# Causal mask moved into the exponent's bound, first inverse on odd columns, scaled transposes and first conv taps moved from VectorE to ScalarE

## Chip, cores and metric
One Trainium2 chip, all 8 of its cores, one launch. The metric is the device time of the slowest core in microseconds. Engines are named as in the profile: PE is TensorE, DVE is VectorE, ACT is ScalarE, POOL is GpSimd, SP is SyncE, whose queue issues the loads.

## What is computed
One decoder layer over 512 tokens of width 2048. Cut to the branch that the change touches:

```python
def causal_depthwise_conv(x, w):            # width 4, per channel
    y = xp[:, 0:seq, :] * w[0]
    for j in range(1, width):
        y = y + xp[:, j:j + seq, :] * w[j]
    return y

qkv = silu(causal_depthwise_conv(qkv, conv_w)); q, k = l2_normalize(q), l2_normalize(k)
g = cumsum(g); diff = g[i] - g[j]
decay = where(causal, exp(where(causal, diff, 0.0)), 0.0)
lower = where(strict, (k_beta @ k.T) * decay, 0.0)
t_inv = inverse(eye + lower)
u = t_inv @ v_beta;  w = t_inv @ (k_beta * exp(g));  k_dec = k * exp(g_last - g)
# scan over chunks:
v_new = u - w @ state;  out = q_dec @ state + qk @ v_new
state = state * exp(g_last) + k_dec.T @ v_new
```

Beside it run a gated linear recurrence (RG-LRU), gates, two branch projections, an output projection and an MLP with 8192 hidden channels.

## The kernel before
Every core computes the last 64 of "its" tokens. Core n gets the input shifted so that its tokens end at column 512. k, v (gated DeltaNet) and x (recurrence) are needed for all 512 columns, in tiles of 128 channels ("wide" tiles k0 to k7, v0 to v7, x0 to x7). Everything else is needed for the own 64 tokens alone ("own" tiles, 512 output channels at once: y, z, q, g, then l and d, the branch projections, o, and u and w of the MLP).

**Weights.** All weights stream in pieces of 128x1024 fp32. SP issues the loads in the order of use. For each piece ACT writes w_hi, the value rounded to fp32r (L963), and DVE writes w_lo, the rest (L1228). PE multiplies with both: three products per block in a wide tile (L735), two in an own tile (L752). There are 4 buffers of the split, so the split of piece n waits until PE has finished piece n - 4. All engines walk the same list of ticks; at the first tick of piece n, ACT and DVE first split piece n + 3 and then do the jobs of the tick. Once the last x tile is through, 14 more load buffers open, and from about 710 us the loads run without a break.

**Order of work.** A planner on the host (`build_schedule`) puts jobs at ticks. A job is a step of one of these chains, with offsets in a unit of planned time from the end of its tile:
- `conv` for each k and v tile: step 0 takes the tile from PSUM, times rstd, into xpad_t (DVE, L1320) and frees the bank; steps 0 to 3 are the four taps into y_t (DVE, L1235 for the first, L1237 for the others); step 4 tanh (ACT, L1011), step 5 s = (tanh + 1) * y (DVE, L1332). For k tiles the norm follows: square (ACT, L1019), column sums on PE (L884), root (ACT, L1025), reciprocal (DVE, L1337), broadcast on PE (L892), product (DVE, L1342), which frees the small bank B_N by the semaphore norm_free. The offsets stand in `CONV_AT`.
- `lru` for each x tile: ten steps, with tanh, exp and root on ACT (L1063 to L1075), the scan on DVE (L1407).
- `invert` and `apply`, 13 and 5 steps, for 8 units: 2 groups of 4 heads times 4 chunks of 128 tokens. Units 3 and 7 are the last chunk of a group, and the only ones whose outputs are kept. Their steps are spread over the segments of the weight stream by the list `STEPS`.
- `fold` adds the two halves of an own tile, and `norm`, `decay`, `qnorm` and `gated` are done once or twice.

**The steps of `invert`, unit u:** step 0, DVE makes g_j - g_i, clamps it at 0 (L1433), ACT takes exp (L1081). Step 1, DVE multiplies with the causal mask (L1443) and beta. Step 2, PE makes k k^T, DVE multiplies it with the coefficient (L1452) to lt and builds the first inverse xts = I - lt * pairs (L1454, L1455), where `pairs` holds a one at (2i, 2i+1), so it is the exact inverse of the 2x2 blocks on the diagonal; then it transposes 32x32 blocks (L1456). Steps 3 to 12 double the block size five times: PE product (L761), DVE masks it into prod_e (L1462), PE product, DVE subtracts (L1472) and transposes (L1473). Between them, step 5: PE transposes v, step 6: DVE scales it by beta to rhs (L1482). Step 9: PE transposes k (in the last chunk it makes q k^T instead), step 10: DVE scales it by exp(g_last - g) to kd (L1491). Step 11 adds the state's part to rhs. ACT's part in `invert` is step 0 and one copy in step 3 (L1092). `apply` uses the inverse and rhs on PE, with two copies on ACT (L1098, L1101) and the subtraction and state update on DVE (L1509, L1514).

Jobs of a tick are done in the order of the list, `invert` and `apply` first. On each engine they wait for semaphores in that order; nothing behind a waiting instruction starts. The masks `causal`, `pairs` and `level` are built once by POOL at the start.

Of the kernel before, what the change touches and what calls it, by code (L numbers as in the profile page):

```python
# [30 lines left out]
P = 128  # L31
# [38 lines left out]
CONV_PARS = CONV * 3 * HEADS  # L70

# [38 lines left out]
CONV_AT = {"k": (0, 0.8, 1.8, 3.0, 4.6, 6.0, 7.4, 9.8, 11.5, 13.0, 14.5), "v": (0, 0.8, 1.8, 3.0, 4.6, 6.0, 7.4)}  # L110
# [208 lines left out]
def build_program(nc, x_t, w_stream, w_ab_in, ab_par_in, par_in, conv_par_in, token_mask_in, lru_w_a, lru_w_x, out):  # L319
    ctx = ExitStack()  # L320
    with ctx:
# [118 lines left out]
        kk_done, vt_done, kt_done, ks_done = sem("kk_done"), sem("vt_done"), sem("kt_done"), sem("ks_done")  # L440
        lt_ready, last_cleared, last_ready, xs_ready = sem("lt_ready"), sem("last_cleared"), sem("last_ready"), sem("xs_ready")
# [50 lines left out]
        def blocks(index):  # L492

            return slice(index * FB, (index + 1) * FB)

# [143 lines left out]
        def _(pool):  # L639
# [15 lines left out]
            chain.then(nc.gpsimd.memset(causal[:, :], 1.0))  # L655
            chain.then(nc.gpsimd.memset(pairs[:, :], 0.0))
            later = pairs[:, :].rearrange("p (b h) -> p b h", h=2)[:, :, 1]
            chain.then(nc.gpsimd.affine_select(out=later, in_=later, compare_op=ALU.not_equal, fill=1.0, base=0,
# [11 lines left out]
            nc.gpsimd.affine_select(out=causal[:, :], in_=causal[:, :], compare_op=ALU.is_ge, fill=0.0,  # L670
# [278 lines left out]
        def _(act):  # L949
# [57 lines left out]
            def conv(m, s):  # L1007
                i = CONV_TILES.index(m)
                if s == 4:
                    act.wait_ge(y_ready, i + 1)  # L1010
                    run(th_t[:, :], y_t[:, :], ACT.Tanh, scale=0.5).then_inc(th_ready, 1)  # L1011
# [65 lines left out]
            def invert(u, s):  # L1077
                last, sc = unit_of(u)[2], sc_of[:, u % 2]
                if s == 0:
# [3 lines left out]
                    if last:  # L1083
                        run(e_g[:, :, 0:TO], g_bc[:, :, P - TO:P], ACT.Exp).then_inc(exp_ready, 1)
                elif s == 3:

                    act.wait_ge(lt_ready, u + 1)
                    if u == 0:
                        act.wait_ge(last_cleared, 1)
                    else:  # L1090
                        act.wait_ge(lxr_done, u)
                    run(ltm_last[0:P // 2, :, P // 2:], lt[0:P // 2, :, P // 2:], ACT.Copy).then_inc(last_ready, 1)  # L1092
# [129 lines left out]
        def _(dve):  # L1222
# [89 lines left out]
            def conv(m, s):  # L1312
# [9 lines left out]
                if s < CONV:  # L1322
                    tap = taps(y_t[:, :], xpad_t[0], 0, T, col, (s,))
                    if s == CONV - 1:
                        tap.then_inc(y_ready, 1)
# [85 lines left out]
            def invert(u, s):  # L1411
                g, c, last = unit_of(u)
                xts, sc = xts_of[u % 2], sc_of[:, u % 2]
                if s == 0:
# [18 lines left out]
                    ts(decay[:, :, :], decay[:, :, :], 0.0, None, ALU.min).then_inc(diff_ready, 1)  # L1433
                elif s == 1:
# [8 lines left out]
                    chain.then(tt(decay[:, :, :], decay[:, :, :], all_heads(causal[:, :]), ALU.mult))  # L1443
# [4 lines left out]
                elif s == 2:  # L1448
# [5 lines left out]
                    chain.then(tt(xts[:, :, :], lt[:, :, :], all_heads(pairs[:, :]), ALU.mult))  # L1454
                    chain.then(tt(xts[:, :, :], all_heads(ident[:, :]), xts[:, :, :], ALU.subtract))  # L1455
# [21 lines left out]
                if s == 6:  # L1477

                    dve.wait_ge(vt_done, u + 1)
                    if u:  # L1480
                        dve.wait_ge(xr_done, u)
                    tt(rhs[:, :, :], bank4(B_XT), per_head(sc[:, 6, :]), ALU.mult).then_inc(vt_used, 1)  # L1482
                elif s == 10:
                    dve.wait_ge(kt_done, u + 1)
                    if last:
                        tt(attn[:, :, :], attn[:, :, :], bank4(B_XT, TO), ALU.mult).then_inc(kt_used, 1)
                    else:
                        if u:

                            dve.wait_ge(state_done, updates_before(u))  # L1490
                        tt(kd[:, :, :], bank4(B_XT), per_head(sc[:, 3, :]), ALU.mult).then_inc(kt_used, 1)  # L1491
# [214 lines left out]
```

## Time and profile before
| what | value |
|---|---|
| time, median of 3 runs | 1165.84 us (1164.23 to 1166.12) |
| time of the profiled execution | 1170.48 us |
| its span, slowest core (1) | 1168.5 us; cores 1154.8 to 1168.5 |
| PE busy | 1019.0 us (87%) |
| DVE busy | 896.6 us (77%), 1142 instructions |
| ACT busy | 692.8 us (59%), 842 instructions |
| DMA | 271.96 MB, mean 233 GB/s |
| chain that ended last | PE 34%, DMA 29%, DVE 22%, ACT 8% |

All times in the profile are microseconds unless they carry ns; start times are counted from the start of the span. Busy time is the sum of an engine's instructions without waits. A row of a timeline gives start, duration, engine, line, operation and tiles, and in brackets how long the engine stood idle before it and what ended that. A row of a group ends with "busy, mean ns of one | idle before". The granted clock (PEclk) is TensorE's, as a share of its full 2.4 GHz.

### The profile page before, as it was taken

To read this page: it belongs to the slowest core of one execution; us is meant where nothing else is said; L and a number is where in the kernel's file an instruction comes from. 1 tells how busy PE (TensorE), PEld (TensorE's weight loads), DVE (VectorE), ACT (ScalarE), POOL (GpSimd) and SP (SyncE) were. 2 spreads that over 40 slices of the span, in tenths; PEclk is the share of its full clock that TensorE was granted. 3 is DMA by queue.
4 is the path that set the end of the run, shared out by engine and by line. 5 is a ranking of instruction groups with operands and counts; after the bars stand their busy time and mean duration, and the time that the engine had idled before them with its cause. 6 is when DMAs were issued, how large, how long until landed. Compare 5 with 4: busy or idle time off the path is not lost.

```text
span 1168.5 us, 13141 instructions; the slowest of 8 cores (1154.8 to 1168.5 us)
## 1 busy us (share of the span) xinstructions
PE 1019.0 (87%) x4744; PEld 770.6 (66%) x4744; DVE 896.6 (77%) x1142; ACT 692.8 (59%) x842; POOL 16.1 (1%) x46
## 2 busy tenths in 40 slices
PE   4999899989999989889898698999978878777777
PEld 3776688877877778777776586576656555444455
DVE  4874878677687779878866668999877877777776
ACT  4763534443434366565535557889877776666664
POOL 2000000000000000000000000000000000000000
PEclk9999989989899899999978798999998998999998
DMA  9632758284737448675725797999999999999994
GB/s 262 192 113 65 219 164 224 84 198 116 218 100 209 134 126 217 172 213 157 182 78 151 238 341 249 334 343 339 336 341 333 339 340 333 337 341 338 335 336 165
DMA packets 70224, 271.96 MB, mean 233 GB/s; under 512 B 8688, under 2 KB 27248, under 8 KB 49168
## 3 DMA queue, kind: packets, MB, share of 16 engines
q1 hardware_dynamic: 68816, 266.86, 74.0%
q0 software_dynamic: 1344, 4.26, 0.9%
q8 instruction: 38, 0.62, 0.2%
q14 instruction: 26, 0.21, 0.1%
HBM read 266.31 MB, written 4.78 MB: 232 GB/s over the span
## 4 chain that ended last, share of the span: by engine, by line
PE 34%; DMA 29%; DVE 22%; ACT 8%; issue 6%; SPq 1%; DVEq 0%; ACTq 0%
DMA w_more<-w_stream_in 16%; PE ps L735 14%; DMA w_raw<-w_stream_in 14%; DVE w_lo L1228 9%; PE ps L752 7%; PE ps L761 6%; ACT w_hi L963 4%; DVE y_t L1237 2%; PE ps L922 2%; PE ps L755 1%; PE ps L848 1%; DVE s_t L1407 1%; SPq L591 0%; PE ps L892 0%; PE ps L909 0%
## 5 line engine op out<-in xcount | busy, mean ns | idle before, releaser
L1228 DVE TENSOR_TENSOR w_lo<-w_raw,w_hi 128x1024 fp32r<-128x1024 f32 x270 | 324.2, 1222 | 117.0 <-ACT w_hi L963 114.8
L963 ACT ACTIVATE w_hi<-w_raw 128x1024 fp32r<-128x1024 f32 x270 | 277.4, 1052 | 183.7 <-PE ps L752 71.9
L1228 DVE TENSOR_TENSOR w_lo<-w_more,w_hi 128x1024 fp32r<-128x1024 f32 x210 | 248.8, 1221 | 57.0 <-ACT w_hi L963 56.3
L963 ACT ACTIVATE w_hi<-w_more 128x1024 fp32r<-128x1024 f32 x210 | 214.4, 1054 | 72.7 <-DMA w_more<-w_stream_in 53.3
L735 PE MATMUL ps<-act_hi,w_hi 128*128 128x512 f32 x384 | 170.0, 443 | 17.9 <-DVE w_lo L1228 14.3
L735 PE MATMUL ps<-act_hi,w_lo 128*128 128x512 f32 x384 | 158.8, 414 | 0.0
L735 PE MATMUL ps<-act_lo,w_hi 128*128 128x512 f32 x384 | 158.7, 413 | 0.0
L752 PE MATMUL ps<-w_hi,u_s 128*128 128x512 f32 x256 | 115.2, 450 | 37.9 <-DVE w_lo L1228 37.7
L752 PE MATMUL ps<-w_hi,own_s 128*128 128x512 f32 x288 | 128.2, 445 | 11.3 <-DVE w_lo L1228 9.3
L752 PE MATMUL ps<-w_hi,h_s 128*128 128x512 f32 x256 | 112.7, 440 | 14.2 <-DVE w_lo L1228 14.1
L752 PE MATMUL ps<-w_lo,own_s 128*128 128x512 f32 x288 | 117.8, 409 | 0.0
L752 PEld LDWEIGHTS ps<-w_hi,u_s 128*128 128x128 f32 x256 | 49.6, 194 | 86.2 <-DVE w_lo L1228 78.9
L752 PE MATMUL ps<-w_lo,u_s 128*128 128x512 f32 x256 | 103.5, 404 | 0.0
L752 PE MATMUL ps<-w_lo,h_s 128*128 128x512 f32 x256 | 103.4, 404 | 0.0
L735 PEld LDWEIGHTS ps<-act_hi,w_hi 128*128 128x128 f32 x384 | 77.1, 201 | 38.0 <-issue 15.6
L735 PEld LDWEIGHTS ps<-act_lo,w_hi 128*128 128x128 f32 x384 | 77.0, 200 | 18.0 <-issue 2.9
L735 PEld LDWEIGHTS ps<-act_hi,w_lo 128*128 128x128 f32 x384 | 76.3, 199 | 18.7
L752 PEld LDWEIGHTS ps<-w_hi,h_s 128*128 128x128 f32 x256 | 50.0, 195 | 49.8 <-DVE w_lo L1228 41.6
L752 PEld LDWEIGHTS ps<-w_hi,own_s 128*128 128x128 f32 x288 | 57.0, 198 | 36.3 <-DVE w_lo L1228 21.1
L922 PE MATMUL ps<-fold,own_sum 128*128 128x64 f32 x368 | 54.5, 293 | 15.8 <-ACT own_sum L1126 10.5
L922 PEld LDWEIGHTS ps<-fold,own_sum 128*128 128x128 f32 x368 | 50.5, 206 | 25.5 <-ACT own_sum L1126 15.3
L752 PEld LDWEIGHTS ps<-w_lo,own_s 128*128 128x128 f32 x288 | 57.0, 198 | 14.5 <-issue 1.4
(273 smaller groups left out, 1236.8 us busy)
## 6 DMA issues: line engine op xcount, KB each, us to landing
w_more<-w_stream_in SPq DMA_DIRECT2D x105, 1024.0 KB, 9.3
w_raw<-w_stream_in SPq DMA_DIRECT2D x158, 512.0 KB, 7.2
w_raw<-w_stream_in SPq DMA_DIRECT2D x56, 1024.0 KB, 9.3
kv_scratch<-s_t POOLq DMA_DIRECT2D x16, 256.0 KB, 3.3
x_raw<-x_t_in SPq DMA_DIRECT2D x3, 1024.0 KB, 15.2
g_bc<-gb_scratch SPq DMA_DIRECT2D x8, 256.0 KB, 7.8
b_bc<-gb_scratch SPq DMA_DIRECT2D x8, 256.0 KB, 11.4
ks<-kv_scratch SPq DMA_DIRECT2D x8, 256.0 KB, 3.1
```

The lines of the kernel that those rows point to most:

```text
L735: mm = nc.tensor.matmul(ps[:, bank, :], wt[:, n % SPLIT, w], a[:, k, :], start=first and kk == 0 and i == 0, stop=last and kk == WIDE_K - ...
L752: mm = nc.tensor.matmul(ps[:, bank, :], a[:, k0, :, :].rearrange("p s t -> p (s t)"), w, start=first and i == 0, stop=last and i == 1)
L755: mm = nc.tensor.matmul(ps[0:2 * NB, B_N, :], bef_s[:, k0, :, :].rearrange("p s t -> p (s t)"), w, start=first and i == 0, stop=last and i ...
L761: mm = nc.tensor.matmul(out4[:, h, :], lhs[:, h, :], rhs[:, h], start=True, stop=True)
L848: mm = nc.tensor.matmul(ps[0:2 * HEADS, B_N, :], wt[:, w], a[:, k, :], start=k == 0 and j == 0, stop=k == KT - 1 and j == 2)
L922: mm = nc.tensor.matmul(ps[:, bank, f * width + n0:(f + 1) * width], own_sum[:, i % 2, f * P:(f + 1) * P], fold[:, :], start=True, stop=True)
L963: run(w_hi[:, n % SPLIT, :], raw(n), ACT.Copy).then_inc(w_hi_ready, 1)
L1228: tt(w_lo[:, n % SPLIT, :], raw(n), w_hi[:, n % SPLIT, :].bitcast(F32), ALU.subtract)\
L1237: tap = stt(out=y, in0=padded[:, at + j:at + j + n], scalar=weight(j), in1=y if j else bias, op0=ALU.mult, op1=ALU.add)
L1407: chain.then(nc.vector.tensor_tensor_scan(tla[:, :], decayed, thi[:, :], 0.0, ALU.mult, ALU.add))
```

## The change
Four edits; the diff below is cut to their core.
- The clamp `min(diff, 0)` becomes `min(diff, causal)`, where causal now holds 0 where a token may be seen and -1000 where not; exp then gives 0 there, and the multiplication with the mask goes.
- The first inverse is built on odd columns only (pairs now holds -1); the even columns, always those of the identity, are copied in by ACT in step 1, with the semaphore xts_even_ready.
- The scalings of the transposed v (step 6) and k (step 10, not in the last chunk) move to ACT, as one instruction per head.
- The first tap of each k and v tile moves to ACT, in its step 0. It waits for bank_free (DVE's xpad) and, after the first tile, for s_ready of the tile before; DVE's second tap waits for it (tap_ready). In `CONV_AT` the second to fourth step move from 0.8, 1.8, 3.0 to 1.8, 2.6, 3.4. In the plan that this gives, steps 1 and 2 of the first k tiles fall on one tick, and step 3 of k4 to k7 falls one tick later, behind the next split.

The hunks are, in this order: the offsets; ACT's `conv`; ACT's `invert`; DVE's `conv`; DVE's `invert`, steps 0, 1, 2, 6 and 10.

```diff
-CONV_AT = {"k": (0, 0.8, 1.8, 3.0, 4.6, 6.0, 7.4, 9.8, 11.5, 13.0, 14.5), "v": (0, 0.8, 1.8, 3.0, 4.6, 6.0, 7.4)}
+CONV_AT = {"k": (0, 1.8, 2.6, 3.4, 4.6, 6.0, 7.4, 9.8, 11.5, 13.0, 14.5), "v": (0, 1.8, 2.6, 3.4, 4.6, 6.0, 7.4)}
...
             def conv(m, s):
                 i = CONV_TILES.index(m)
+                kind, head, bank, uses, _ = TILES[m]
+                if s == 0:
+                    first = "qkv".index(kind) * HEADS + head
+                    act.wait_ge(bank_free[bank], uses + 1)
+                    if i == 0:
+                        act.wait_ge(conv_par_loaded, 16)
+                    else:
+                        act.wait_ge(s_ready, i)
+                    run(y_t[:, :], xpad_t[0][:, 0:T], ACT.Copy, scale=conv_par[:, first:first + 1]).then_inc(tap_ready, 1)
...
+                elif s == 1:
+                    if u >= 2:
+                        act.wait_ge(vnew_done, u - 1)
+                    else:
+                        act.wait_ge(const_ready, 4)
+                    run(odd_of(xts_of[u % 2][:, :, :], 0), half_heads(odd(ident[:, :], 0)), ACT.Copy)\
+                        .then_inc(xts_even_ready, 1)
+                elif s == 6:
+                    act.wait_ge(vt_done, u + 1)
+                    if u:
+                        act.wait_ge(xr_done, u)
+                    for h in range(GH):
+                        inst = run(rhs[:, h, :], bank4(B_XT)[:, h, :], ACT.Copy, scale=sc[:, 6, h:h + 1])
+                    inst.then_inc(vt_used, 1)
+                elif s == 10 and not last:
+                    act.wait_ge(kt_done, u + 1)
+                    if u:
+                        act.wait_ge(state_done, updates_before(u))
+                    for h in range(GH):
+                        inst = run(kd[:, h, :], bank4(B_XT)[:, h, :], ACT.Copy, scale=sc[:, 3, h:h + 1])
+                    inst.then_inc(kt_used, 1)
...
-                if s < CONV:
+                if s == 1:
+                    dve.wait_ge(tap_ready, i + 1)
+                if 1 <= s < CONV:
...
-                    ts(decay[:, :, :], decay[:, :, :], 0.0, None, ALU.min).then_inc(diff_ready, 1)
+                    tt(decay[:, :, :], decay[:, :, :], all_heads(causal[:, :]), ALU.min).then_inc(diff_ready, 1)
...
-                    chain.then(tt(decay[:, :, :], decay[:, :, :], all_heads(causal[:, :]), ALU.mult))
...
-                    chain.then(tt(xts[:, :, :], lt[:, :, :], all_heads(pairs[:, :]), ALU.mult))
-                    chain.then(tt(xts[:, :, :], all_heads(ident[:, :]), xts[:, :, :], ALU.subtract))
+                    xts_odd = odd_of(xts[:, :, :])
+                    if u >= 2:
+                        dve.wait_ge(vnew_done, u - 1)
+                    chain.then(tt(xts_odd, odd_of(lt[:, :, :]), half_heads(odd(pairs[:, :])), ALU.mult))
+                    chain.then(tt(xts_odd, xts_odd, half_heads(odd(ident[:, :])), ALU.add))
+                    dve.wait_ge(xts_even_ready, u + 1)
                     nc.vector.transpose(flat(xs), flat(xts)).then_inc(xs_ready, 1)
...
-                    tt(rhs[:, :, :], bank4(B_XT), per_head(sc[:, 6, :]), ALU.mult).then_inc(vt_used, 1)
...
-                        tt(kd[:, :, :], bank4(B_XT), per_head(sc[:, 3, :]), ALU.mult).then_inc(kt_used, 1)
```

## Rows read from the trace of the kernel before
**Rows 1.** Busy time by stretch (columns are in the first row).
```profile
core 1: us, PE busy (x) PEld busy (x) DVE busy (x) ACT busy (x) POOL busy (x), PEclk, DMA share, GB/s
...
60.00:420.00 360.00, 342.10 (x1762) 276.27 (x1761) 263.08 (x417) 157.45 (x199) 9.84 (x18) 0.95 0.55 151
420.00:710.00 290.00, 252.11 (x1311) 205.30 (x1310) 223.05 (x317) 161.48 (x198) 0.00 (x0) 0.92 0.66 191
710.00:1150.00 440.00, 370.51 (x1453) 247.01 (x1452) 362.00 (x343) 332.82 (x387) 0.00 (x0) 0.96 1.00 335
```

**Rows 2.** Timeline of PE, idle before and its releaser in brackets.
```profile
64.16 1.05 PE L884 MATMUL ps<-ones,th_t 128*128 128x1 f32 x8 [1.63 <-ACT th_t L1019]
...
191.65 1.05 PE L884 MATMUL ps<-ones,th_t 128*128 128x1 f32 x8 [1.10 <-ACT th_t L1019]
...
256.08 0.50 PE L735 MATMUL ps<-act_hi,w_hi 128*128 128x512 f32 x1 [1.15 <-DVE w_lo L1228]
...
429.94 1.37 PE L909 MATMUL ps<-y_t,w_gx 128*128 128x512 f32 x2 [3.54 <-ACTq L1065]
...
474.01 1.10 PE L761 MATMUL ps<-prod_e,xts 128*128 128x64 f32 x8 [3.14 <-DVE prod_e L1462]
```

**Rows 3.** Who waited for whom, PE, 420 to 710 us.
```profile
PE ps L761 <- DVE prod_e L1462: 17.5, 9, 7.4
```

**Rows 4.** The chain that ended last: start us, us, what.
```profile
65.21 4.44 PE ps L735 x12
...
70.55 2.80 PE ps L735 x12
```

**Rows 5.** Groups of DVE by form, whole span.
```profile
L1472 DVE TENSOR_TENSOR decay<-decay,ps 128x256 f32<-128x256 f32 x32 | 13.4, 419 | 18.4 <-PE ps L761 18.1
...
L1235 DVE TENSOR_SCALAR y_t<-xpad_t,conv_par 128x512 f32<-128x512 f32 x16 | 7.8, 487 | 0.6
...
L1443 DVE TENSOR_TENSOR decay<-decay,causal 128x512 f32<-128x512 f32 x8 | 5.5, 692 | 0.3
L1454 DVE TENSOR_TENSOR xts<-lt,pairs 128x512 f32<-128x512 f32 x8 | 5.5, 692 | 0.3
...
L1482 DVE TENSOR_TENSOR rhs<-ps,sc 128x512 f32<-128x512 f32 x8 | 5.2, 653 | 0.0
...
L1433 DVE TENSOR_SCALAR decay<-decay 128x512 f32<-128x512 f32 x8 | 3.4, 427 | 0.3
```

**Rows 6.** Groups of ACT by form, whole span.
```profile
L1126 ACT ACTIVATE own_sum<-ps,r_col 128x512 f32<-128x512 f32 x30 | 20.3, 677 | 7.6 <-PE ps L752 3.7 <-PE ps L755 3.5 <-ACT th_t L1063 0.2
...
L1128 ACT ACTIVATE own_sum<-ps 128x512 f32<-128x512 f32 x16 | 9.4, 588 | 5.3 <-PE ps L752 5.2
...
L1171 ACT ACTIVATE u_s<-mix 128x256 fp32r<-128x256 f32 x16 | 6.4, 401 | 0.0
...
L1044 ACT ACTIVATE y_t<-token_mask,par 128x512 f32<-128x512 f32 x8 | 5.8, 721 | 18.7 <-DVE s_t L1400 18.7
...
L1003 ACT ACTIVATE gb_tok<-ps 128x128 f32<-128x128 f32 x1 | 0.3, 259 | 0.0
```

**Rows 7.** Timeline around the first conv tile, one row of DVE, two of ACT.
```profile
55.26 0.68 DVE L1320 TENSOR_TENSOR xpad_t<-ps,rstd 128x512 f32<-128x512 f32 x1
...
51.80 1.06 ACT L963 ACTIVATE w_hi<-w_raw 128x1024 fp32r<-128x1024 f32 x1 [0.17 <-ACT rstd L969]
...
63.48 0.63 ACT L1019 ACTIVATE th_t<-s_t 128x512 f32<-128x512 f32 x1 [1.79 <-DVE s_t L1332]
```

**Rows 8.** Timeline of ACT in unit 4.
```profile
460.86 0.69 ACT L1126 ACTIVATE own_sum<-ps,r_col 128x512 f32<-128x512 f32 x1 [0.19 <-ACT th_t L1063]
...
471.32 2.94 ACT L963 ACTIVATE w_hi<-w_raw 128x1024 fp32r<-128x1024 f32 x3
```

**Rows 9.** The chain that ended last, three VectorE rows of it.
```profile
269.84 0.65 DVE rhs L1482
...
600.13 0.65 DVE rhs L1482
...
649.41 0.70 DVE decay L1443
```

More of the change, by code:

```diff
@@ L70 @@
 CONV_PARS = CONV * 3 * HEADS
+MASKED = -1000.0
 HALF = 512
@@ L440, in build_program @@
         kk_done, vt_done, kt_done, ks_done = sem("kk_done"), sem("vt_done"), sem("kt_done"), sem("ks_done")
+        xts_even_ready, tap_ready = sem("xts_even_ready"), sem("tap_ready")
         lt_ready, last_cleared, last_ready, xs_ready = sem("lt_ready"), sem("last_cleared"), sem("last_ready"), sem("xs_ready")
@@ L494, in blocks, with odd, odd_of, half_heads @@
             return slice(index * FB, (index + 1) * FB)
+        def odd(mask, at=1):
+            return mask.rearrange("p (b two) -> p b two", two=2)[:, :, at]
+        def odd_of(tile3d, at=1):
+            return tile3d.rearrange("p h (b two) -> p h b two", two=2)[:, :, :, at]
+        def half_heads(mask):
+            return mask.unsqueeze(1).to_broadcast([P, GH, P // 2])
         def half_of(tile3d, n, odd=0):
@@ L654, in _ @@
                                     base=-NB, pattern=[[-1, NB]], channel_multiplier=1).then_inc(const_ready, 1)
-            chain.then(nc.gpsimd.memset(causal[:, :], 1.0))
+            chain.then(nc.gpsimd.memset(causal[:, :], 0.0))
             chain.then(nc.gpsimd.memset(pairs[:, :], 0.0))
-            later = pairs[:, :].rearrange("p (b h) -> p b h", h=2)[:, :, 1]
-            chain.then(nc.gpsimd.affine_select(out=later, in_=later, compare_op=ALU.not_equal, fill=1.0, base=0,
+            later = odd(pairs[:, :])
+            chain.then(nc.gpsimd.affine_select(out=later, in_=later, compare_op=ALU.not_equal, fill=-1.0, base=0,
                                                pattern=[[-2, P // 2]], channel_multiplier=1))
@@ L669, in _ @@
                     pattern=[[2 * s, P // (2 * s)], [0, s]], channel_multiplier=-1))
-            nc.gpsimd.affine_select(out=causal[:, :], in_=causal[:, :], compare_op=ALU.is_ge, fill=0.0,
+            nc.gpsimd.affine_select(out=causal[:, :], in_=causal[:, :], compare_op=ALU.is_ge, fill=MASKED,
                                     base=0, pattern=[[1, P]], channel_multiplier=-1).then_inc(masks_ready, 1)
@@ L1476, in invert @@
                         tt(part, part, compact(bank4(B_XT, P // 2), n), ALU.subtract).then_inc(x_ready, 1)
[L1477 to L1481, printed above, removed]
-                    tt(rhs[:, :, :], bank4(B_XT), per_head(sc[:, 6, :]), ALU.mult).then_inc(vt_used, 1)
-                elif s == 10:
-                    dve.wait_ge(kt_done, u + 1)
+                if s == 10:
                     if last:
+                        dve.wait_ge(kt_done, u + 1)
                         tt(attn[:, :, :], attn[:, :, :], bank4(B_XT, TO), ALU.mult).then_inc(kt_used, 1)
-                    else:
-                        if u:
-                            dve.wait_ge(state_done, updates_before(u))
-                        tt(kd[:, :, :], bank4(B_XT), per_head(sc[:, 3, :]), ALU.mult).then_inc(kt_used, 1)
                     if c == 0:
```

## The prediction
> **What bounds the kernel.** I read the windows first, to see which engine fills each stretch. From 710 to 1150 us the DMA engines are full (share 1.00) and the weight stream sets the pace; nothing of the change runs there, so it only starts that stretch earlier or later. Before it they are half idle (0.55 and 0.66) and TensorE is the fullest, but not full: it is busy 342.10 of 360 us and 252.11 of 290 us, so 18 and 38 us are waits [rows 1]. The change can move no more than these waits, and what it moves of them moves the end one for one. TensorE's timeline says where they are [rows 2]: short, each in front of one small matmul, ended by VectorE or ScalarE. The largest kind after 420 us is the wait for prod_e of the inversion, 17.5 us in 9 [rows 3]. Cores 0, 2, 5 and 7 show the same waits in the same places, to 0.1 us for most, so they come from the order of the work and can be costed singly. After a wait the clock sometimes stays down: behind the wait at 64.16 twelve wide matmuls take 4.44 us, a little later twelve take 2.80 [rows 4]. That 1.6 us comes or goes with a wait.
>
> **The change on VectorE.** Prices are from [rows 5]. The first tap goes: 16 x 0.487 = 7.8 us. The clamp of 0.427 becomes a full tensor_tensor; nearest is the mask pass on the same tiles, 0.692, so 8 x 0.265 = 2.1 us more. The mask pass goes: 8 x 0.692 = 5.5 us. The two passes that build the first inverse (L1454 and L1455, equal) go to every second column, 256 elements instead of 512. No row has a step of two columns; the lower bound is L1472, 256 elements in short strided runs, 0.419, the upper bound no gain, 0.692. I take 0.42, as the same halving is in that row: 16 x 0.27 = 4.4 us less. The scalings of rhs and kd go: 14 x 0.652 = 9.1 us. Net 24.7 us less of the 486 us of work between 60 and 710 us [rows 1].
>
> The Trainium skill (SBUF - State Buffer, section Door 1: The DMA port swizzle) says that SBUF is read in 16-byte lines, that two hits per line are needed for full speed, and that a crossing costs. A step of two fp32 columns has exactly two hits, so by that rule too 0.42 would hold; with one missed the passes would stay near 0.69. No run so far shows it.
>
> **The change on ScalarE.** Prices are from [rows 6]. A tap is the shape of the bias product, 0.721: 16 of them, 11.5 us. The even-column copy is 256 elements from SBUF, 0.401: 8, 3.2 us. The scaled transposes become 4 instructions each: a 128x128 read of PSUM takes 0.259, and a per-partition scale adds 0.677 - 0.588 = 0.09 (own_sum with and without), so 0.35 each. Between 4 x 0.26 = 1.04 and 4 x 0.35 = 1.40 per tile; successive ScalarE instructions overlap a little, so I take 1.15, against 0.65 that VectorE gives up. 14 tiles, 16 us. All of it adds some 31 us to an engine that is busy 157 of 360 and 161 of 290 us [rows 1]; as a share it fits, and only its place in the queue counts.
>
> The Trainium skill (ScalarE: Activation LUTs, section Rules for kernel authors) says to put multiplications and additions on VectorE rather than ScalarE. Its section What ACT_TABLE_LOAD costs gives 186 ns plus 0.833 ns per element plus about 93 ns for a per-partition operand; by that the four scalings would be an estimated 1.26 us and not 1.15, which moves the sum by 0.1 us. This rule speaks against the moves, and the slower rival below is what it would mean here.
>
> **New waits.** ScalarE's queue is in order and holds the weight splits (w_hi) that VectorE and then TensorE need. A tap in it waits for VectorE's xpad of that tile; behind it stand the next split and the next jobs. The splits run three pieces ahead of TensorE, which mostly hides 1.5 us. Place by place:
> 1. **k0 and k1.** Now the split w_hi starts at 51.80 while VectorE computes rstd; xpad of k0 starts at 55.26 and takes 0.68 [rows 7]. With the tap ahead of it the split starts at about 56.6, VectorE's w_lo (before the remaining taps) ends about 1.2 us later than now, and so y_t. Then the tap of k1 stands ahead of k0's square, which now starts at 63.48 [rows 7]: it must wait for k1's xpad and then take 0.72, 1.3 us more. The wait of 1.63 at 64.16 [rows 2] becomes about 4: **+2.4**.
> 2. **k4**, ahead of the wait at 191.65. The tap again holds back two splits, and the third tap is moved behind a w_lo, while VectorE saves the mask pass, a tap and half of two passes: **+0.9**.
> 3. **Unit 1**, the waits up to 256.08 (1.15, and 0.5 just before). VectorE is the chain: mask pass gone, two passes halved, 1.2 us, and the tap's 0.5 less the dearer clamp: **-1.4**.
> 4. **Unit 4**, the wait of 3.54 at 429.94. The dearer clamp (0.27) and the even-column copy (0.33 net of overlap) are both ahead of the tanh that frees the bank: **+0.6**.
> 5. **Unit 4's rhs**, the wait of 3.14 at 474.01. ScalarE runs without a gap from own_sum at 460.86 to the splits at 471.32 [rows 8]. The four scalings go in ahead of own_sum: **+1.1**.
> 6. **rhs on the chain.** At 269.84 and 600.13 [rows 9] VectorE's 0.65 stands ahead of a wait of TensorE and ScalarE is idle: 2 x 0.65, **-1.3**.
> 7. **Unit 7**, the chain from the mask pass at 649.41 [rows 9] on: 0.69 and 2 x 0.27, **-1.2**. It sets when the last recurrent head ends, and with it the start of the full DMA stretch.
> 8. The other waits (the other k and v tiles, qnorm, units 5 and 6) get -0.6 to +0.6 each; I find -0.2 together, with 1.5 either way.
> kd costs nothing: at its three late places ScalarE waits for TensorE anyway; without that cover each would cost 1.15. SP's and GpSimd's queues keep their instructions and order. Each bare number of microseconds here is in the rows named or a difference of them.
> Sum: 2.4 + 0.9 - 1.4 + 0.6 + 1.1 - 1.3 - 1.2 - 0.2 = **+0.9 us** on the profiled execution's 1170.5 us. The median of the three runs is 1165.84, 0.4% below that; the same 0.9 gives **1166.7 us**. About 0.2% (2.3 us) is what a measurement of this kernel can tell from no change.
>
> **Rivals.**
> - **Relief of VectorE pays** (0.28). From 420 to 710 us VectorE is busy 223 us and ends most waits of TensorE. Per unit it loses 0.69 - 0.27 + 0.54 + 0.65 + 0.65 = 2.3 us; for five units 11 us. If half of it meets a wait, as the 38 us of waits allow, and the taps hide, it is -5.5: 1160.3. For it: the prod_e waits [rows 3]. Against: at 429.94 and 474.01 VectorE itself waits for ScalarE's split.
> - **ScalarE's queue becomes the bound** (0.22). Place: the stretches of units 4 to 7 where a recurrent head's tanh, exp and root and a gate's tanh share ScalarE with the unit. There the even-column copy (0.33) and the four scalings (1.15) delay the next split. If all four units pay, 4 x 1.5 = 6 us instead of the 1.7 in the sum, +5: 1171.0. It decides from the point where ScalarE has no idle time between the scalings and the next split. For it: [rows 8]. Against: elsewhere ScalarE sits waiting for TensorE. This is the page's rule as a mechanism here.
> - **The halves are not halves** (0.08). If step-two passes take 0.69, items 3 and 7 lose 0.5 each and 2 loses 0.5: +1.5, 1168.2.
> - **The forecast**, costs and gains cancel (0.42): 1163.5 to 1169.5, the width from item 8 and one clock drop of 1.6 us more or less, for instance behind the longer wait of item 2.
>
> **Range and chances.** 1160.0 to 1171.5 takes in the centres of all cases. Faster: the first rival and a little of the forecast's lower end, 0.30. Slower: the second, half of the third, and the forecast's upper end, 0.33. Same: 0.37.
>
> **What would show it.** Right: the wait at 64 us near 4 us and ended by the square; the one at 474 near 4.3; those at 256 and 271 shorter; odd-column passes at 0.42 us; ScalarE busy some 31 us more, VectorE 25 less; the DMA-full stretch begins within 2 us of now. Wrong: the early waits unchanged (then the tap's handover is hidden), the prod_e waits clearly under 17.5 us in sum (relief), or new w_lo waits after 420 us (ScalarE).

## The result, and the profile after
| | before | after |
|---|---|---|
| time, median | 1165.58 us (4 runs, 1164.23 to 1166.12) | 1171.51 us (4 runs, 1169.51 to 1172.97) |
| profiled execution, its span | 1170.48 us, 1168.5 us | 1169.51 us, 1167.4 us (core 7) |
| ratio of the times | 1 | 1.0055, 95% interval 1.0040 to 1.0071 |

The change makes the kernel slower by 0.55%, 5.9 us. The forecast was 1166.7 us, range 1160.0 to 1171.5. The two profiled executions do not show this loss: the one of before lies 4.9 us above its own median. So where the time went is read from TensorE's waits and from stretches of the span, and what a part of the change is worth comes from timed runs.

Busy time by stretch, after (columns in the first row):
```profile
core 7: us, PE busy (x) PEld busy (x) DVE busy (x) ACT busy (x) POOL busy (x), PEclk, DMA share, GB/s
60.00:420.00 360.00, 336.14 (x1741) 271.56 (x1741) 245.69 (x388) 174.31 (x246) 9.83 (x18) 0.95 0.54 149
420.00:710.00 290.00, 252.59 (x1322) 206.14 (x1320) 216.25 (x307) 170.26 (x231) 0.00 (x0) 0.92 0.62 192
```
Against [rows 1]: VectorE lost 17.4 and 6.8 us, ScalarE gained 16.9 and 8.8. The work moved as planned, but TensorE of this core is not busy for 23.9 us up to 420 us, where core 1 had 17.9 before.

Groups of DVE by form, after (they answer [rows 5]):
```profile
L1522 DVE TENSOR_TENSOR decay<-decay,ps 128x256 f32<-128x256 f32 x32 | 13.4, 419 | 16.5 <-PE ps L773 16.2
...
L1480 DVE TENSOR_TENSOR decay<-decay,causal 128x512 f32<-128x512 f32 x8 | 5.5, 692 | 0.3
...
L1503 DVE TENSOR_TENSOR xts<-lt,pairs 128x256 f32<-128x256 f32 x8 | 3.4, 426 | 0.3
```
Groups of ACT by form, after (they answer [rows 6]):
```profile
L1029 ACT ACTIVATE y_t<-xpad_t,conv_par 128x512 f32<-128x512 f32 x16 | 11.6, 725 | 53.2 <-DVE xpad_t L1365 53.2
...
L1120 ACT ACTIVATE rhs<-ps,sc 128x128 f32<-128x128 f32 x32 | 9.1, 367 | 3.5 <-PE ps L805 3.1 <-ACT th_t L1084 0.3
L1128 ACT ACTIVATE kd<-ps,sc 128x128 f32<-128x128 f32 x24 | 6.8, 365 | 0.5 <-ACT s_t L1091 0.2 <-PE ps L815 0.2
...
L1112 ACT ACTIVATE xts<-ident 128x256 f32<-128x256 f32 x8 | 3.4, 427 | 0.5 <-ACT s_t L1091 0.4
```
The reader should first see that the prices were right (the tap 0.725 us, a tile of rhs 9.1 / 8 = 1.14 us, an odd-column pass 0.426 us), and then the number behind the bar in the first row of ACT. **ScalarE stands idle for 53.2 us ahead of the 16 taps, and VectorE's xpad ends it.** In all that time nothing behind the tap in ScalarE's queue starts, the weight splits included. The idle time is uneven: v2's tap has 13.75 us of it, the other fifteen 2.6 us each in the mean.
```profile
153.83 0.72 ACT L1029 ACTIVATE y_t<-xpad_t,conv_par 128x512 f32<-128x512 f32 x1 [13.75 <-DVE xpad_t L1365]
```

Timeline of ACT around the first two k tiles, after (start, duration, ..., idle before in brackets; [rows 7] is before):
```profile
54.60 0.72 ACT L1029 ACTIVATE y_t<-xpad_t,conv_par 128x512 f32<-128x512 f32 x1 [4.36 <-DVE xpad_t L1365]
55.23 1.04 ACT L975 ACTIVATE w_hi<-w_raw 128x1024 fp32r<-128x1024 f32 x1
...
63.95 0.72 ACT L1029 ACTIVATE y_t<-xpad_t,conv_par 128x512 f32<-128x512 f32 x1 [2.40 <-DVE xpad_t L1365]
64.58 0.61 ACT L1040 ACTIVATE th_t<-s_t 128x512 f32<-128x512 f32 x1
```
The square of k0 (L1040) could have run when VectorE had finished s_t, but k1's tap stands ahead of it. TensorE waits for the square. VectorE's part of the split around k0, before on core 1, then after:
```profile
56.50 1.23 DVE L1228 TENSOR_TENSOR w_lo<-w_raw,w_hi 128x1024 fp32r<-128x1024 f32 x1
```
```profile
56.38 1.23 DVE L1273 TENSOR_TENSOR w_lo<-w_raw,w_hi 128x1024 fp32r<-128x1024 f32 x1 [1.81 <-ACT w_hi L975]
```
Counted from the start of k0's xpad (55.26 before, 53.88 after), w_lo starts after 1.24 us in the kernel before and after 2.50 us in the changed one. The taps of k0 stand behind it in VectorE's queue, so y_t is late by the same 1.3 us.

Timeline of PE, after (against [rows 2]):
```profile
65.25 1.86 PE L896 MATMUL ps<-ones,th_t 128*128 128x1 f32 x8 [4.10 <-ACT th_t L1040]
...
99.89 1.16 PE L904 MATMUL ps<-ident,rs_t 128*128 128x128 f32 x8 [2.25 <-DVE rs_t L1384]
...
151.06 0.80 PE L764 MATMUL ps<-w_hi,own_s 128*128 128x512 f32 x1 [6.22 <-DVE w_lo L1273]
...
185.08 1.16 PE L773 MATMUL ps<-ks 128*128 128x128 f32 x8 [1.01 <-DMA vs<-kv_scratch]
197.83 1.05 PE L896 MATMUL ps<-ones,th_t 128*128 128x1 f32 x8 [0.94 <-ACT th_t L1040]
...
253.82 1.13 PE L773 MATMUL ps<-vnew,ltm_last 128*128 128x128 f32 x8 [2.38 <-ACT vnew L1143]
266.56 1.10 PE L773 MATMUL ps<-prod_e,xts 128*128 128x64 f32 x8 [0.89 <-DVE prod_e L1512]
...
433.09 2.07 PE L921 MATMUL ps<-y_t,w_gx 128*128 128x512 f32 x2 [4.11 <-ACTq L1086]
478.92 1.97 PE L773 MATMUL ps<-prod_e,xts 128*128 128x64 f32 x8 [4.13 <-DVE prod_e L1512]
```
The sum over the prod_e waits, 420 to 710 us (against [rows 3]):
```profile
PE ps L773 <- DVE prod_e L1512: 17.4, 8, 7.4
```
Two rows of before were not on my list of steps, the same wait at the root of k and what TensorE did behind it. From its timeline, then from its chain of waits:
```profile
97.03 1.16 PE L892 MATMUL ps<-ident,rs_t 128*128 128x128 f32 x8 [0.82 <-DVE rs_t L1337]
```
```profile
98.18 0.93 PE ps L752 x4
99.11 2.80 PE ps L735 x12
```
The chain after, at the same place:
```profile
97.43 1.07 ACT w_hi L975
...
98.52 1.22 DVE w_lo L1273
99.74 0.10 DVE rs_t L1384
...
99.89 1.16 PE ps L904 x8
101.04 1.44 PE ps L764 x4
102.48 3.84 PE ps L747 x12
```
The wait is 1.43 us longer, and the same 16 matmuls behind it take 5.28 us instead of 3.73: 1.55 us more. The granted clock (third number from the end of a row of windows) goes with it, before and then after:
```profile
98.00:101.00 3.00, 3.00 (x15) 2.46 (x14) 1.56 (x3) 2.25 (x2) 0.00 (x0) 1.00 0.00 0
```
```profile
101.00:104.00 3.00, 3.00 (x10) 2.28 (x9) 2.20 (x4) 2.26 (x2) 0.00 (x0) 0.54 0.00 0
```
0.54 is close to the lower of the two levels, 1.2 GHz. TensorE had stood idle for 2.25 us just before. This is core 7; the wait is 2.22 to 2.25 us on all eight cores of this execution, but the slower matmuls follow on cores 2, 3, 4 and 7 alone. On the other four they run as before. From core 0:
```profile
100.55 2.80 PE ps L747 x12
```

### The profile page after: what moved, and what is told of

It is laid out like the page before. It is cut to its first block, busy times and chain, and to the rows that moved or that the text cites. A ratio compares the mean times of both kernels' runs of the same rounds, so it can differ in the third digit from the quotient of the medians.

```text
span 1167.4 us, 13207 instructions; the slowest of 8 cores (1157.8 to 1167.4 us)
## 1 busy us (share of the span) xinstructions
PE 1014.2 (87%) x4744; PEld 767.4 (66%) x4744; DVE 874.2 (75%) x1104; ACT 719.7 (62%) x922; POOL 16.1 (1%) x46
## 4 chain that ended last, share of the span: by engine, by line
PE 37%; DMA 24%; DVE 21%; ACT 10%; issue 6%; SPq 1%; DVEq 0%; ACTq 0%
PE ps L747 14%; DMA w_more<-w_stream_in 14%; DMA w_raw<-w_stream_in 11%; DVE w_lo L1273 10%; PE ps L764 9%; PE ps L773 6%; ACT w_hi L975 5%; PE ps L934 2%; DVE y_t L1282 2%; PE ps L767 1%; PE ps L860 1%; DVE s_t L1454 1%; PE ps L904 1%; PE ps L921 1%; SPq L603 1%
## 5 line engine op out<-in xcount | busy, mean ns | idle before, releaser
L747 PEld LDWEIGHTS ps<-act_hi,w_hi 128*128 128x128 f32 x384 | 76.7, 200 | 36.2 <-issue 14.6
## 6 DMA issues: line engine op xcount, KB each, us to landing
b_bc<-gb_scratch SPq DMA_DIRECT2D x8, 256.0 KB, 11.1
```

The lines of the kernel that those rows point to most:

```text
L747: mm = nc.tensor.matmul(ps[:, bank, :], wt[:, n % SPLIT, w], a[:, k, :], start=first and kk == 0 and i == 0, stop=last and kk == WIDE_K - ...
```

## The experiments
The twelve kernels were timed in three batches (e1 to e4, e5 to e8, e9 to e12), each on one chip beside the kernel before; their ratios are to that. Medians are not compared between batches, as the one of before was 1166.39, 1168.15 and 1167.04 us in the three. The row "after" is a fourth comparison. Where I take the difference of two ratios, the interval beside it is worked out from both of theirs. For the traces I split the time at three instructions of ScalarE: the start of rstd (L969 before), of gb_tok (L1003) and of the copy to lru_s that ends the last recurrent part (L1216). Durations and TensorE's waits over 0.25 us, means of the eight cores of the one profiled execution:

| kernel | taps on ACT | ratio (95%) | rstd to gb_tok, of it waits | gb_tok to lru_s, of it waits |
|---|---|---|---|---|
| before | none | 1 | 103.5, 8.3 | 501.1, 35.0 |
| after | 16 | 1.0055 (1.0040 to 1.0071) | 110.1, 12.5 | 498.1, 37.2 |
| e1_no_taps | none | 0.9960 (0.9946 to 0.9974) | 103.0, 8.4 | 496.2, 33.7 |
| e2_taps_only | 16 | 1.0082 (1.0061 to 1.0103) | 110.5, 12.6 | 503.7, 39.0 |
| e3_k03_on_dve | 12 | 1.0005 (0.9992 to 1.0018) | 107.4, 10.4 | 497.9, 36.2 |
| e4_scalings_back | 16 | 1.0084 (1.0066 to 1.0101) | 110.8, 12.6 | 502.5, 37.2 |
| e5_tap_later | 16, later | 0.9961 (0.9942 to 0.9979) | 101.9, 7.8 | 501.1, 33.7 |
| e6_early_v_back | 10 | 0.9981 (0.9970 to 0.9992) | 104.2, 8.4 | 498.6, 36.0 |
| e7_mask_only | none | 1.0016 (0.9996 to 1.0035) | 102.9, 8.4 | 503.4, 35.9 |
| e8_u4_rhs_dve | none | 0.9936 (0.9923 to 0.9948) | 103.0, 8.4 | 494.5, 32.8 |
| e9_kd_only_act | none | 0.9982 (0.9952 to 1.0013) | 102.8, 8.6 | 497.1, 34.8 |
| e10_rhs_only_act | none | 0.9951 (0.9921 to 0.9981) | 103.0, 8.4 | 495.3, 33.1 |
| e11_later_taps_u4 | 16, later | 0.9935 (0.9899 to 0.9972) | 102.0, 7.6 | 497.2, 33.8 |
| e12_scalings_only | none | 0.9982 (0.9956 to 1.0009) | 102.9, 8.4 | 501.4, 35.8 |

Two cores of e5's profiled execution ran at a clock of 0.91, so its last column is high: without them it is 497.6 us and not 501.1.

### First: which part costs?
**e1_no_taps**: after, with the taps and `CONV_AT` of before.
```diff
+def act_tap(kind, index):
...
+    return False
...
-                if s == 0:
+                if s == 0 and act_tap(kind, head):
...
-                if 1 <= s < CONV:
+                if int(act_tap(kind, head)) <= s < CONV:
```


> The kernel after, with all first taps back on VectorE and the old offsets; mask, odd columns and scalings stay as changed. Theory T (the taps in ScalarE's queue cost about 6 us before 155 us of the span, the rest of the change gains about 3 us in the units): 1161.5 to 1164, so 2 to 4 us under the kernel before, and the wait near 64 us is 1.6 us again. Rival S (the scalings in ScalarE's queue cost the time): 1168 or more. Rival C (the time is lost to a lower clock that has no place): about 1169 to 1171.

**e2_taps_only**: before, with the taps and the new `CONV_AT` and nothing else.
```diff
+                if s == 0:
+                    first = "qkv".index(kind) * HEADS + head
...
+                if s == 1:
+                    dve.wait_ge(tap_ready, i + 1)
-                if s < CONV:
+                if 1 <= s < CONV:
```


> The kernel before, with only the first taps on ScalarE and the new offsets. Theory T: 1170 to 1173, 5 to 7 us over the kernel before, with the wait near 64 us at about 4 us and the one near 146 us at 6 us or more. Rival S: within 2 us of the kernel before.

**e3_k03_on_dve**: after, with the tap of k0 to k3 back on VectorE at the old offsets.
```diff
+    return not (kind == "k" and index < 4)
...
-                if s == 0:
+                if s == 0 and act_tap(kind, head):
```


> The kernel after, with the first tap of k0 to k3 alone back on VectorE at the old offsets; k4 to k7 and all v tiles keep it on ScalarE. If the loss is the handover of the first k tiles (waits near 64 and 97 us): 1165 to 1167.5. If all 16 taps cost alike, a quarter of 6 us comes back: 1170. If the taps of the other tiles gain: under 1164.

**e4_scalings_back**: after, with rhs and kd scaled by VectorE again.
```diff
-                    for h in range(GH):
-                        inst = run(rhs[:, h, :], bank4(B_XT)[:, h, :], ACT.Copy, scale=sc[:, 6, h:h + 1])
...
+                    tt(rhs[:, :, :], bank4(B_XT), per_head(sc[:, 6, :]), ALU.mult).then_inc(vt_used, 1)
```


> The kernel after, with the scalings of rhs and kd back on VectorE. Theory T: they were worth little either way (+1.1 at 474 us, -1.3 at 271 and 608 us), so 1170.5 to 1173. Rival S: 1165 to 1168.

The taps carry the whole loss, on either ground: alone they cost 0.82%, 9.6 us, and taking them out of the changed kernel gives back 1.0055 - 0.9960 = 0.95%, 11.1 us (8.7 to 13.5). Without them the change is a gain of 0.4%. The cost is more than I expected (about 6 us, and 5 to 7 for e2). e3, at 1166.6 us, fell where the handover of the first k tiles carries the loss. e4 went against both of its theories: the scalings are worth some 0.3%, 3.4 us (0.7 to 6.1), to the changed kernel, and not nothing.

TensorE's timeline of e1 at the places that got longer:
```profile
60.96 1.05 PE L904 MATMUL ps<-ones,th_t 128*128 128x1 f32 x8 [1.63 <-ACT th_t L1048]
...
92.78 1.16 PE L912 MATMUL ps<-ident,rs_t 128*128 128x128 f32 x8 [0.84 <-DVE rs_t L1392]
...
141.73 0.80 PE L772 MATMUL ps<-w_hi,own_s 128*128 128x512 f32 x1 [5.45 <-DVE w_lo L1281]
```
1.63, 0.84 and 5.45 us, as in the kernel before, for 4.10, 2.25 and 6.22. From rstd to gb_tok the taps cost 7.1 us (110.1 against 103.0): 4.1 us of it is waits, and 3.0 us TensorE took longer for the same work (waits under 0.25 us included).

### Second: why do the taps cost, and which?
**e5_tap_later**: after, all 16 taps still on ScalarE, but a step later, so that the next split stands ahead of the tap.
```diff
-CONV_AT = {"k": (0, 1.8, 2.6, 3.4,
+CONV_AT = {"k": (0, 0.8, 2.6, 3.4,
...
-                if s == 0:
+                if s == 1:
                     first = "qkv".index(kind) * HEADS + head
...
-                if s == 1:
+                if s == 2:
                     dve.wait_ge(tap_ready, i + 1)
-                if 1 <= s < CONV:
-                    tap = taps(y_t[:, :], xpad_t[0], 0, T, col, (s,))
+                if 2 <= s < CONV:
+                    tap = taps(y_t[:, :], xpad_t[0], 0, T, col, (1, 2) if s == 2 else (s,))
```


> The changed kernel with all 16 first taps still on ScalarE, but one step later (0.8 behind the tile's end instead of 0), so that they stand behind the next splits rather than ahead of them; VectorE does the second and third tap together at 2.6. Work on each engine as in the changed kernel (1171.5 us in its own comparison). Theory Q (the taps cost 9 to 11 us because a tap at the head of ScalarE's queue waits for VectorE's xpad and holds back the split behind it): the waits near 65, 100 and 150 us fall back by half or more, the wait for the kv scratch load near 183 us goes, and the time is 1162 to 1167 us. Theory W (the tap costs because y_t is complete later, whatever stands behind it in the queue): the third tap still ends no earlier than in the changed kernel, so the waits keep 4.1, 2.2 and 6.2 us and the time stays at 1169 to 1173 us.

It comes out at 0.9961, the same as with all taps on VectorE. Its group of taps on ACT, and PE's timeline:
```profile
L1029 ACT ACTIVATE y_t<-xpad_t,conv_par 128x512 f32<-128x512 f32 x16 | 11.5, 720 | 16.8 <-DVE xpad_t L1365 16.6 <-ACT rs_t L1046 0.2
```
```profile
60.86 1.05 PE L896 MATMUL ps<-ones,th_t 128*128 128x1 f32 x8 [1.10 <-ACT th_t L1040]
65.71 1.16 PE L904 MATMUL ps<-ident,rs_t 128*128 128x128 f32 x8 [0.90 <-DVE rs_t L1384]
...
93.36 1.16 PE L904 MATMUL ps<-ident,rs_t 128*128 128x128 f32 x8 [1.36 <-DVE rs_t L1384]
...
141.65 0.80 PE L764 MATMUL ps<-w_hi,own_s 128*128 128x512 f32 x1 [4.76 <-DVE w_lo L1273]
```
ScalarE does the same 11.5 us of taps, but idles 16.8 us ahead of them and not 53.2, and 10.28 of the 16.8 are again v2's tap. The three long early waits fall to 1.10, 1.36 and 4.76 us; a new one of 0.9 appears at 65.71. So **the work of the tap costs nothing that can be measured, its place does**: first in the queue, where it holds back what stands behind it. This is theory Q. Two things move at once here, the tap behind the split and k1's tap behind k0's square, and the run does not tell their shares. Nor are the new offsets of VectorE's taps the cause, as e5 keeps them (2.6 and 3.4) and the cost is gone. Theory W took y_t to be as late as before in this run; it is not (w_lo starts 0.72 us after the start of xpad, below), so the late y_t is a link of Q's chain and not a rival to it. The one part of Q that failed is the wait for the scratch load: it stays, 0.6 to 2.2 us on all eight cores.

ScalarE's queue around the first tile, e5, where the split at 49.02 now stands ahead of the tap and nothing waits behind it:
```profile
49.02 1.06 ACT L975 ACTIVATE w_hi<-w_raw 128x1024 fp32r<-128x1024 f32 x1 [0.17 <-ACT rstd L981]
53.21 0.73 ACT L1029 ACTIVATE y_t<-xpad_t,conv_par 128x512 f32<-128x512 f32 x1 [3.12 <-DVE xpad_t L1365]
...
60.18 0.63 ACT L1040 ACTIVATE th_t<-s_t 128x512 f32<-128x512 f32 x1 [1.80 <-DVE s_t L1379]
60.78 0.72 ACT L1029 ACTIVATE y_t<-xpad_t,conv_par 128x512 f32<-128x512 f32 x1
```
k0's square now comes ahead of k1's tap, as before the change. That the first wait is even shorter than before comes from VectorE, which goes from xpad (52.49) straight to w_lo, without a tap of 0.49 us between them:
```profile
53.21 1.23 DVE L1273 TENSOR_TENSOR w_lo<-w_raw,w_hi 128x1024 fp32r<-128x1024 f32 x1
```

**e6_early_v_back**: after, with the taps of k0 to k3 and of v0 and v1 on VectorE.
```diff
+    return not ((kind == "k" and index < 4) or (kind == "v" and index < 2))
```


> The changed kernel with the first taps of k0 to k3 and of v0 and v1 back on VectorE at their old places; the other ten stay on ScalarE. It stands between the kernel with k0 to k3 back (ratio 1.0005 to the kernel before) and the one with all 16 back (0.996). Theory P (the remaining cost of the taps sits at two places, v0 ahead of the wait at 97 us and v1 ahead of the wait at 146 us, and in what they push: the kv scratch load and the clock behind them): the waits read 0.8 and 5.4 us, no wait for the kv scratch load near 181 us, and the ratio is 0.996 to 0.998, some 1162 to 1163 us. Theory L (the cost is spread over the other taps, k4 to k7 and v2 to v7): ratio 0.9995 to 1.001, 1165 to 1167 us.

With e3 and e1 it gives a ladder, each step a difference of two ratios times 1166 us: k0 to k3 cost 5.8 us (1.0055 to 1.0005), v0 and v1 2.8 us (to 0.9981), the other ten 2.4 us together (to 0.9960). Each step has an interval of 2.0 to 2.4 us either way. So most sits early, as theory P had it, and the other ten are not free, though their share is hardly clear of noise. The waits are 0.83 and 5.43 us as before (in e3, with v0 and v1 on ScalarE, they are 2.04 and 6.21); the one for the scratch load is not gone:
```profile
181.34 2.08 PE L781 MATMUL ps<-ks 128*128 128x128 f32 x8 [2.86 <-DMA vs<-kv_scratch]
```
Over 0.25 us it shows on 2 of 8 cores of the kernel before and on all 8 of every kernel that has taps of v2 and v3 on ScalarE, wherever in the queue they stand; without them on 2 to 3 cores of each. By the code the load follows the store of the group's last head, which follows y_t; that this order is the cause I only argue, no run isolates it. This part of the taps' cost is not cured by the later place.

### Third: the parts that gain
**e7_mask_only**: before, with the mask in the exponent's bound alone.
```diff
-            chain.then(nc.gpsimd.memset(causal[:, :], 1.0))
+            chain.then(nc.gpsimd.memset(causal[:, :], 0.0))
...
-                    ts(decay[:, :, :], decay[:, :, :], 0.0, None, ALU.min).then_inc(diff_ready, 1)
+                    tt(decay[:, :, :], decay[:, :, :], all_heads(causal[:, :]), ALU.min).then_inc(diff_ready, 1)
...
-                    chain.then(tt(decay[:, :, :], decay[:, :, :], all_heads(causal[:, :]), ALU.mult))
```


> The kernel before with one part of the change: the mask goes into the bound of the exponent, so a 0.69 us pass per unit goes and the clamp gets 0.27 us dearer; all else on its old engine. Theory M (VectorE's time counts only where it is the chain, units 1 and 7): -0.4 us at each of the two, +0.3 us ahead of unit 4's wait at 430 us, together -0.5 us, ratio 0.9985 to 1.0005. Theory V (VectorE's time counts in each unit from 420 us on): 8 x 0.42 = 3.4 us less, ratio 0.997.

No gain: 1.0016, from 0.9996 to 1.0035. 3.4 us of VectorE's work are gone and the time doesn't fall, so theory V is out. Theory M's band (to 1.0005) lies at the lower end of the interval. The wait at unit 4 (3.54 us before) reads 3.77 to 3.81 on the eight cores, about the dearer clamp's 0.27 us.

**e8_u4_rhs_dve**: e1 with the scaling of unit 4's rhs back on VectorE.
```diff
-                elif s == 6:
+                elif s == 6 and u != 4:
...
+                if s == 6 and u == 4:
+                    tt(rhs[:, :, :], bank4(B_XT), per_head(sc[:, 6, :]), ALU.mult).then_inc(vt_used, 1)
```


> The changed kernel with all first taps back on VectorE (ratio 0.996) and in addition the scaling of unit 4's rhs back on VectorE; the other six rhs and the seven kd scalings stay on ScalarE. Theory S4 (those four ScalarE instructions stand ahead of own_sum and make the wait at 474 us one us longer): the wait goes from 4.1 back to 3.1 us and the time is 1 us less than without taps, ratio 0.995. Rival (the clock after that wait decides, not the wait itself): the time is the same as without taps or up to 1 us more, ratio 0.996 to 0.997, with TensorE's granted clock behind 474 us lower in the records.

The wait that was 4.15 us in e1 is down to what it was in the kernel before:
```profile
465.72 1.97 PE L781 MATMUL ps<-prod_e,xts 128*128 128x64 f32 x8 [3.12 <-DVE prod_e L1520]
```
Step 5 of the prediction is confirmed with its size, 1.0 us. The time fell by more, from 0.9960 to 0.9936, 2.8 us with an interval of 2.2 either way, so the rival, by which it would not fall, is not borne out. What stood in ScalarE's queue there, in the changed kernel ([rows 8] is before):
```profile
464.74 1.14 ACT L1120 ACTIVATE rhs<-ps,sc 128x128 f32<-128x128 f32 x4 [0.17 <-ACT th_t L1084]
465.75 0.71 ACT L1171 ACTIVATE own_sum<-ps,r_col 128x512 f32<-128x512 f32 x1
```

**e9_kd_only_act**, **e10_rhs_only_act**: e1 with rhs, or kd, back on VectorE; **e12_scalings_only**: before, with both scalings on ScalarE. (There are 8 scalings of rhs and 6 of kd; the expectations of e8 and e9 count them wrongly.)
```diff
-                    for h in range(GH):
-                        inst = run(rhs[:, h, :], bank4(B_XT)[:, h, :], ACT.Copy, scale=sc[:, 6, h:h + 1])
...
-                    for h in range(GH):
-                        inst = run(kd[:, h, :], bank4(B_XT)[:, h, :], ACT.Copy, scale=sc[:, 3, h:h + 1])
```


> The changed kernel without the taps (ratio 0.996 to the kernel before) and with the seven scalings of rhs back on VectorE: of the scalings only the six or seven of kd stay on ScalarE. Theory K (kd gives the gain of the scalings: it stands on VectorE between the splits and the next unit's first passes, while rhs on ScalarE costs one us at unit 4): the wait at 465 to 474 us is back at 3.1 us and the ratio is 0.993 to 0.9955. Theory R (rhs gives it, as it is on the chain of the inversion at 270 and 600 us): those waits go back from 1.5 to 2.1 and from 2.2 to 2.8 us and the ratio is 0.998 to 1.0005.

> The changed kernel without the taps and with the scalings of kd back on VectorE: only rhs stays on ScalarE. Theory R (rhs gives the gain of some 4 us): ratio 0.996 to 0.9975, with the waits at 262 and 596 us at 1.5 and 2.2 us as without the taps. Theory K (kd gives it): ratio 0.999 to 1.001, and the long and low-clock stretches from 320 to 420 us come back.

> The kernel before with one part of the change: rhs and kd are scaled on ScalarE, in four instructions each; mask, first inverse and taps as before. Theory A (the scalings gain by themselves what putting them back cost the changed kernel, 4.4 us): ratio 0.995 to 0.9975. Theory B (they gain only together with the shorter chain of mask and first inverse; my prediction costed them at about 0: +1.1 at unit 4, -1.3 at units 1 and 6): ratio 0.999 to 1.001.

The intervals of this batch are about 0.3% either way, so e9 and e10 cannot be told apart, and e12 (0.9982) lies between its two theories. Their waits are clear: with rhs on ScalarE the waits at 271 and 608 us [rows 9] are 1.46 and 2.23 us, without it 2.06 and 2.83: 0.6 us each, step 6 of the prediction. A third wait, for prod_e near 337 us (2.21 before), follows on most cores: 2.20 in e9, 1.63 in e10 and e12. Theory K's band for e10 (0.999 to 1.001) lies above the interval, so rhs has some part in the gain; how much is not shown.

**e11_later_taps_u4**: e5 with unit 4's rhs on VectorE.
```diff
-                elif s == 6:
+                elif s == 6 and u != 4:
```


> The changed kernel with the first taps on ScalarE but one step later (that kernel alone: ratio 0.9961, waits 1.1, 1.4 and 4.8 us near 62, 95 and 142 us) and with unit 4's rhs back on VectorE (that alone, on the kernel without taps: 0.9936 against 0.996). If the two add, as they touch different waits: early waits as with the later taps, the wait near 465 us 3.1 instead of 4.1 us, ratio 0.991 to 0.9945, 1156 to 1160 us. Rival (the later taps' gain before 150 us is given back from 150 to 650 us, where that kernel took 501 us and the kernel without taps 496 us, and unit 4 does not change that): ratio 0.995 to 0.997.

0.9935, where the two edits add, and it ties with e8. The interval takes in e5's 0.9961 too, so that they add is likely and not shown; the waits are as expected (1.11, 1.38, 4.76 us, and 3.12 at unit 4). Both kernels are faster than before and after. e8 has the narrower interval and is the simpler: it has no tap on ScalarE, and no run shows that the taps earn anything there even in their better place.

## Why the prediction was wrong
**The step that failed is the price of the taps.** It stood in steps 1 and 2 of the new waits, +3.3 us with what VectorE gets back, and in the sentence "The splits run three pieces ahead of TensorE, which mostly hides 1.5 us". The taps cost 9.6 us (e2, 7.1 to 12.0) to 11.1 us (after against e1): about three times the forecast, as each holds back what stands behind it in ScalarE's queue. The rest of the sum, steps 3 to 8, was forecast at -2.4 us and measured at -4.7 us with an interval from -6.3 to -3.0 (e1). Point by point:

1. **k0 and k1**: the wait was forecast at about 4 us and is 4.10. Right in mechanism, place and size. But I stopped there: k0 to k3 together cost 5.8 us (e3), of which this is 2.5.
2. **k4, at 191.65**: forecast +0.9. The wait itself went from 1.10 to 0.94, but 13 us ahead of it the wait for the scratch load is new (point 5). Together the two take 2.05 us in the mean of the eight cores, for 1.00 before. So the size came out, by a wait that I had not named: that is luck.
3. **The tiles that I did not list.** v0 holds back the split, and with it the root of k, and the wait at 97 us goes from 0.82 to 2.25; at 146 us it goes from 5.43 to 6.22. Both are back with the taps of v0 and v1 on VectorE (e6); that the second is v1's I take from the order of the tiles. I had put all of these into step 8 at -0.2 us. The assumption behind it was a holdup of 1.5 us per tap. Leaving out v2, the taps show 2.6 us of idle ScalarE and 0.7 us of work each: that is 3.4 us. The rows of before held this number already: from the end of rstd's root to xpad ScalarE would have to stand still for over 4 us (51.6 to 55.9) [rows 7], and I used it only for k0.
4. **The clock.** I allowed one drop of 1.6 us more or less. 3.0 of the 7.1 us up to gb_tok are TensorE's longer running time, in part behind the wait at 97 us: slower matmuls follow it on none of the eight cores before, and on four of them after.
5. **The scratch load** of the first group became a wait of 0.8 to 2.7 us. I named SP's queue as unchanged, which was true, but its load now became ready later.
6. **Unit 4**: wait 430 forecast +0.6, measured 3.54 to 4.11; wait 474 forecast +1.1, measured 3.14 to 4.13. Right. What step 4 left out is that the three later waits of its kind (L909 before) grow too, from 1.81, 1.28 and 2.75 us to 2.02, 1.55 and 3.00; e7, which has only the dearer clamp, shows the same three at 2.10, 1.55 and 3.01.
7. **Units 1 and 6** (step 6): forecast -0.65 each, measured -0.6 each. Step 3 forecast 1.4 us less around 256 us: the waits of 0.50 and 1.15 there are gone in the changed kernel, but one of 2.38 at 253.82 stands where 1.41 did, and one of 0.89 for prod_e at 266.56 where core 1 had none. That is 3.27 us for 3.06, so nothing of the 1.4 was gained; in e1, without the taps, the same waits are 1.67, 0.99 and 0.95. Step 7, unit 7: the largest wait stays at 7.38, unchanged to 0.01 us, and no gain can be read from the waits around it.
8. **Work**: VectorE -24.7 us forecast, -24.2 measured from 60 to 710 us; ScalarE's parts are 11.6, 3.4, 9.1 and 6.8 us, 30.9 in sum, for 31 forecast. As successive instructions overlap, the engines' busy time over the whole span moves by less: VectorE from 896.6 to 874.2 us, ScalarE from 692.8 to 719.7.

The Trainium skill (SBUF - State Buffer, section Door 1: The DMA port swizzle) says that two hits in a 16-byte line are enough for full speed, and so spoke for 0.42 us with a step of two fp32 columns. The trace agrees: 0.426 us.

The Trainium skill (ScalarE: Activation LUTs, section Rules for kernel authors) speaks against putting multiplications on ScalarE. Here it held for the taps in their first place (e2, 1.0082), not in their later one (e5, 0.9961), and not for the scalings (e4 against after, 1.0084 against 1.0055). For the taps the place in the queue decided.

**The rivals.** "ScalarE's queue becomes the bound" had the right kind of mechanism, and its 1171.0 us is close to the measured 1171.51 by luck, as its place was wrong: I put it into units 4 to 7, where it costs 1.0 us at unit 4, and it is the queue of the k and v tiles before 160 us. "Relief of VectorE pays" describes the rest of the change: -4.7 us without the taps, for -5.5 forecast. Its reason was not confirmed, though: the sum of prod_e waits is 17.4 us for 17.5 (unit 4's rose by 1.0, the others fell by 1.1), and the mask's 3.4 us of relief bought nothing (e7). Of the 4.9 us by which e1 is shorter than before from gb_tok to lru_s, 1.3 are waits; the rest is TensorE's running time. "The halves are not halves" is out: a pass takes 0.426 us.

**Still open:** why the scalings gain 3.4 us. Putting them back leaves the waits of that stretch at 37.2 us in sum; the 4.4 us more that gb_tok to lru_s then takes are in TensorE's running time (465.3 against 460.9 us), at a mean granted clock of 0.945 against 0.954 from 160 to 660 us. That ratio of clocks would make 4.4 us of 461, so it is stretches at the lower clock, in one execution of each; what makes them fewer was not isolated, and the timed size has an interval of 2.7 us either way. How much of it is rhs and how much kd is open too (e9, e10).

## What to carry to other kernels
An instruction moved to another engine can cost, beside its duration, all the time that it stands at the head of the new queue waiting for its operand; the second number is the one to work out, for every place and not just the first, and putting the instruction behind what others need (e5) can take the cost away without moving the work. Read the engine's "idle before" of the new instruction first (53.2 us against 11.6 us of work here), and then see for each place whether something that others need stands behind it: v2's 13.75 us are part of that sum, and 10.28 of them are still there in e5, where the cost is gone. Relief of an engine buys nothing where it isn't the last to arrive, so undo a change part by part: a package that lost 0.55% held one part worth -0.4%.

## What I had not expected of the hardware
The same wait can be followed by slower matmuls on one core and not on the next. At the wait near 97 us, 0.8 us long, no core of the kernel before shows any behind it, and with 1.38 us (e5) none does either. With 2.2 us four of eight cores of the changed kernel take 1.55 us longer over the next sixteen matmuls, at a granted clock of 0.54 on core 7, and four do not. With 2.04 us (e3) it is six of eight. Where it happens, the second cost is as large as the first: 1.55 us behind 1.43 us more of waiting. Behind the wait of 1.63 us at 64 us the kernel before shows twelve in 4.44 us [rows 4], and core 7 of e1, with the same wait, shows none slower than usual. So the price of a wait is read from all eight cores and not from one. And kernels with nearly the same sum of waits, like after and e4, can differ by 4 us in how long TensorE's own work takes, at a mean clock of 0.954 against 0.945.
